# MLP of a streaming encoder layer: from five blocks of 416 columns to four of 512 prompt rows, with the 32 sample rows multiplied on their own

## The chip, the cores and the metric

The kernel runs on one core of one Trainium2 chip. The metric is the device time of one execution in microseconds (us). TensorE (PE in the rows) multiplies; VectorE (DVE), ScalarE (ACT) and GpSimd (POOL) work elementwise; SyncE (SP) issues most of the loads.

## What is computed

One layer of an encoder: an RWKV branch and a band attention branch share an input projection and are merged into the residual `x`; then follows the part that this change is about, and a last norm. There are 2048 prompt rows and 32 sample rows; each group has its own modulation vectors, and both share all weights, in float32.

```python
h2 = modulate(x, P["norm_mlp_g"][l], sh2, sc2)        # rms_norm(x, g) * (1 + sc2) + sh2
x = x + g2 * (jnp.square(jax.nn.relu(h2 @ P["w_ff1"][l])) @ P["w_ff2"][l])
...
y = rms_norm(x, final_norm_g)
# D_MODEL = 1024, D_FF = 4096; w_ff1 (1024, 4096), w_ff2 (4096, 1024)
```

## The kernel before, in words

The stages run one after the other, each as a block of its own: constants, modulation vectors, first norm, input projection with RWKV, attention, merge (`build_merge`), and last `build_mlp`, which this change rewrites. Everything is kept turned: channels on the 128 partitions, rows of the sequence along the free axis. Stage before stage, x lies in memory as `x2T` with 2080 columns, the 2048 prompt rows and behind them the 32 sample rows.

**Products.** A float32 product is made from two parts of each operand: `hi` is the value rounded to float32r (ScalarE, `ACT.Copy` into a float32r tile) and `lo` is the rest (VectorE, a subtraction). `split_products` (L1640) issues, for each slice of 128 of the inner axis, three matmuls hi·hi, hi·lo and lo·hi into one PSUM bank, with 128x128 of weights as the stationary operand and 416 columns of x as the moving one. The transposes and the sums of squares (a product with ones) are plain float32 matmuls.

**Blocks and units.** `build_mlp` takes x in NB = 5 blocks of BW = 416 columns. The last block holds 384 prompt columns and the 32 sample columns, so the modulation is applied in two pieces in every block (`PIECES`), the second one with vectors copied from `k.tail`. A block has 64 units of 24 matmuls; each unit reads one strip of 1024x128 of weights. Units 0 to 31 make the hidden rows (one tile of 128 each, f = 0..31); units 32 to 63 make the output in groups of four (m = 0..7, quarter q = 0..3 of the inner 4096), adding the quarters of one m in PSUM. So all 32 hidden tiles, hi and lo, are kept for a block (`hidden_hi`, `hidden_lo`, 32 x 416 each).

**Order on the engines.** Each engine has its own program, walked unit by unit. SP loads strips into `ff_raw`, four deep: strip s waits until `ff_lo` of strip s-4 is made (L2072, L2073). ScalarE makes `ff_hi` of strip u+1 (L2052), relu of unit u into `hidden` (L2094) and `hidden_hi` of unit u-1 (L2099). VectorE makes `ff_lo` of strip u+1 (L2056), squares the hidden tile (L2153), makes `hidden_lo` (L2156), and in the second half adds the gated output to x (L2162). `ff_hi` and `ff_lo` are two deep, so those of unit u+1 are made while unit u is multiplied.

**Work between.** The final norm of the block before and the norm of the next one are spread over the units by two tables. `final_at`: squares in units 1 to 8, sum by TensorE in unit 10, root and reciprocal in unit 11, the scaled y in 12 to 19, four groups of eight transposes in 21, 23, 25 and 27, each then copied by ScalarE to the one tile `y_rows` and stored. `next_at` does the same for the norm and h2 of the next block in the second half. At unit 29 VectorE waits for the last transposes and copies `x_next` to `x_now` (`move`, L2143). On SP the load of the following `x_next` stands behind strip 32 and waits for that copy, and the strips behind it in the queue wait with it. For block 1 the norm stands before the first unit, and for block 5 the final norm stands behind the last one; nothing covers these two.

The middle three blocks are one loop in the program, the first and last are written out.

Of the kernel before, what the change touches and what calls it, by code (L numbers as in the profile page):

```python
# [16 lines left out]
F32 = mybir.dt.float32  # L17
# [4 lines left out]
ds = bass.ds  # L22
# [1821 lines left out]
SUBS = [(0, P), (P, P), (2 * P, P), (SPLIT_AT, DEC)]  # L1844


class Mlp:
# [4 lines left out]
    def __init__(self, ctx, nc, k):  # L1852
        self.k = k

        def sb(name, shape, dt=F32):
            return ctx.enter_context(nc.sbuf_tensor(name, shape, dt))

        def sem(name):
            return ctx.enter_context(nc.semaphore(name))
        self.raw = sb("ff_raw", [P, 4, KD, P])  # L1860
        self.whi, self.wlo = sb("ff_hi", [P, 2, KD, P], F32R), sb("ff_lo", [P, 2, KD, P], F32R)
        self.hhi, self.hlo = sb("h2_hi", [P, KD, BW], F32R), sb("h2_lo", [P, KD, BW], F32R)
        self.uhi, self.ulo = sb("hidden_hi", [P, FF_T, BW], F32R), sb("hidden_lo", [P, FF_T, BW], F32R)
        self.r = sb("hidden", [P, 2, BW])
        self.xa, self.xn = sb("x_now", [P, KD, BW]), sb("x_next", [P, KD, BW])
        self.sq = sb("squares2", [P, 2, BW])
        self.acc = sb("squares_added", [P, BW])
        self.nrm = sb("norms", [P, BW])
        self.h = sb("h2", [P, 2, BW])
        self.yo = sb("y_rows", [P, D])  # L1870
        self.cur = sb("tail_now", [P, 2, 24])
        self.ones = sb("ones", [P, P])
        self.ps = [ctx.enter_context(nc.psum_tensor(f"ff_ps{j}", [P, 512], F32)) for j in range(2)]
        self.pn = [ctx.enter_context(nc.psum_tensor(f"norm_ps{j}", [P, 512], F32)) for j in range(2)]
        self.pt = [ctx.enter_context(nc.psum_tensor(f"rows_ps{j}", [P, D], F32)) for j in range(2)]
        self.w_loaded = [sem(f"ff_loaded{j}") for j in range(4)]
        self.x_loaded = sem("x2_loaded")
        self.y_stored = sem("y_stored")
        u = list(range(UNITS))
        self.hi_s, self.lo_s = Steps(ctx, nc, "ff_hi_made", u), Steps(ctx, nc, "ff_lo_made", u)  # L1880
        self.mm_s = Steps(ctx, nc, "ff_products", u)
        self.relu_s, self.uhi_s = Steps(ctx, nc, "relu", range(FF_T)), Steps(ctx, nc, "hidden_hi_made", range(FF_T))
        self.sq_s, self.ulo_s = Steps(ctx, nc, "hidden_squared", range(FF_T)), Steps(ctx, nc, "hidden_lo_made", range(FF_T))
        self.x_s = Steps(ctx, nc, "x3", ["moved"] + list(range(KD)))

        ks = list(range(KD))
        self.n_sq, self.f_sq = Steps(ctx, nc, "next_squares", ks), Steps(ctx, nc, "final_squares", ks)
        self.n_acc, self.f_acc = Steps(ctx, nc, "next_squares_added", ks[1:]), Steps(ctx, nc, "final_squares_added", ks[1:])
        self.n_pe, self.f_pe = Steps(ctx, nc, "next_sums", ["sum"]), Steps(ctx, nc, "final_sums", ["sum", "t0", "t1", "t2", "t3"])
        self.n_rms, self.f_rms = Steps(ctx, nc, "next_rms", ["rms"], base=1), Steps(ctx, nc, "final_rms", ["rms"], base=1)  # L1890
        self.n_dve = Steps(ctx, nc, "next_norm", ["vec", "rstd", ("n", 0)] + [x for j in ks[1:] for x in (("n", j), ("lo", j - 1))] + [("lo", KD - 1)], base=1)
        self.n_act = Steps(ctx, nc, "next_affine", [(s, j) for j in ks for s in ("h", "hi")], base=1)
        self.f_dve = Steps(ctx, nc, "final_norm", ["rstd"] + ks)
        self.f_act = Steps(ctx, nc, "final_rows", ["t0", "t1", "t2", "t3"])

    def strip(self, s):
        k = self.k
        if s < FF_T:
            return k.w_ff1.rearrange("(k p) n -> p k n", p=P)[:, :, s * P:(s + 1) * P]
        m, q = (s - FF_T) // 4, (s - FF_T) % 4  # L1900
        return k.w_ff2[q * D:(q + 1) * D, m * P:(m + 1) * P].rearrange("(k p) n -> p k n", p=P)


    def next_at(self, u):

        v = u - FF_T
        if 3 <= v < 3 + KD:
            yield "sq", v - 3
        if v == 12:
            yield "sum", 0  # L1910
        if v == 13:
            yield "mean", 0
        if 14 <= v < 14 + 2 * KD and v % 2 == 0:
            yield "h", (v - 14) // 2

    def final_at(self, u):
        if 1 <= u < 1 + KD:
            yield "sq", u - 1
        if u == 10:
            yield "sum", 0  # L1920
        if u == 11:
            yield "mean", 0
        if 12 <= u < 12 + KD:
            yield "y", u - 12
        if u in (21, 23, 25, 27):
            yield "t", (u - 21) // 2


def build_mlp(nc, k):
    with ExitStack() as ctx:  # L1930
# [4 lines left out]
        PIECES = ((0, SPLIT_AT, 0), (SPLIT_AT, BW, 1))  # L1935


        def next_sync(sp, b, turn):
            w.x_s.wait(sp, "moved", turn - 1)
            sp.dma_start(w.xn[:, :, :], x2T[:, :, ds(b * BW, BW)]).then_inc(w.x_loaded, 16)  # L1940

        def next_act(act, part, j, turn):
            if part == "sq":
                act.wait_ge(w.x_loaded, 16 * turn)
                if j >= 2:
                    w.n_acc.wait(act, max(j - 2, 1), turn)
                w.n_sq.done(act.activation(w.sq[:, j % 2, :], w.xn[:, j, :], ACT.Square), j)
            if part == "mean":

                w.n_pe.wait(act, "sum", turn)  # L1950
                if not isinstance(turn, int) or turn > 1:
                    w.f_dve.wait(act, KD - 1, turn - 2)
                w.n_rms.done(act.activation(w.nrm[:, :], w.pn[0][:, 0:BW], ACT.Sqrt, scale=1.0 / D, bias=k.eps[:, 0:1]), "rms")
            if part == "h":
                w.n_dve.wait(act, ("n", j), turn)
                for c0, c1, tail in PIECES:
                    scale = w.cur[:, 0, j:j + 1] if tail else k.gain2[:, j, 0:1]
                    shift = w.cur[:, 0, 8 + j:9 + j] if tail else k.mod[:, 24 + j, 0:1]
                    ins = act.activation(w.h[:, j % 2, c0:c1], w.h[:, j % 2, c0:c1], ACT.Identity, scale=scale, bias=shift)  # L1959
                w.n_act.done(ins, ("h", j))  # L1960
                w.n_act.wait(act, ("h", j), turn)
                w.n_act.done(act.activation(w.hhi[:, j, :], w.h[:, j % 2, :], ACT.Copy), ("hi", j))

        def next_dve(dve, part, j, turn, b):
            if part == "mean":
                w.n_dve.done(dve.tensor_copy(w.cur[:, 0, :].unsqueeze(1), k.tail[:, ds(b, 1), :]), "vec")
                w.n_rms.wait(dve, "rms", turn)
                w.n_dve.done(dve.reciprocal(w.nrm[:, :], w.nrm[:, :]), "rstd")
            if part == "h":
                w.n_dve.wait(dve, "rstd", turn)  # L1970
                if j >= 2:
                    w.n_dve.wait(dve, ("lo", j - 2), turn)
                w.n_dve.done(dve.tensor_tensor(w.h[:, j % 2, :], w.xn[:, j, :], w.nrm[:, :], ALU.mult), ("n", j))

                for i in ([j - 1] if j else []) + ([j] if j == KD - 1 else []):
                    w.n_act.wait(dve, ("hi", i), turn)
                    w.n_dve.done(dve.tensor_tensor(w.hlo[:, i, :], w.h[:, i % 2, :], w.hhi[:, i, :].bitcast(F32), ALU.subtract), ("lo", i))

        def next_pe(pe, part, j, turn):
            if part == "sum":  # L1980
                w.n_acc.wait(pe, KD - 1, turn)
                w.n_pe.done(pe.matmul(w.pn[0][:, 0:BW], w.ones[:, :], w.acc[:, :], start=True, stop=True), "sum")  # L1982

        def next_pool(pool, part, j, turn):
            if part == "sq" and j:
                w.n_sq.wait(pool, j, turn)
                if j >= 2:
                    w.n_acc.wait(pool, j - 1, turn)
                before = w.sq[:, 0, :] if j == 1 else w.acc[:, :]
                w.n_acc.done(pool.tensor_tensor(w.acc[:, :], before, w.sq[:, j % 2, :], ALU.add), j)  # L1990


        def final_act(act, part, j, turn, rows):
            if part == "sq":
                w.x_s.wait(act, KD - 1, turn)
                if j >= 2:
                    w.f_acc.wait(act, max(j - 2, 1), turn)
# [35 lines left out]
        def final_pool(pool, part, j, turn):  # L2033
            if part == "sq" and j:
                w.f_sq.wait(pool, j, turn)
                if j >= 2:
                    w.f_acc.wait(pool, j - 1, turn)
# [264 lines left out]
```

## Time and profile before

| what | value |
|---|---|
| runs of the kernel | 4221.31, 4227.38 (median), 4232.47 us |
| the profiled execution's own time | 4230.03 us |
| its span, first to last instruction | 4228.3 us |
| TensorE busy | 3868.8 us (91%), 33480 matmul records |
| VectorE, ScalarE, GpSimd busy | 42%, 29%, 10% |
| mean granted TensorE clock over the span | 0.959 of full speed |

The times of single rows come from the one profiled execution. Its own time is 0.06% above the median of the runs. A matmul's record lasts from its start until its result is out, so neighbours overlap and the mean of one record is longer than the distance between two of them; the distance is found by dividing a stretch by its count. A plain float32 matmul leaves two records, a float32r matmul and a transpose one.

### The profile page before, as it was taken

How to read it: one execution, taken by the hardware profiler on the slowest of the kernel's cores; microseconds unless marked ns; L12 is line 12 of the kernel's file. 1: busy time of each engine (PE TensorE's matmuls, PEld its weight loads, DVE VectorE, ACT ScalarE, POOL GpSimd, SP SyncE). 2: the span in 40 equal slices, each digit the busy share in tenths (PEclk: the TensorE clock that was granted, in tenths of full speed). 3: DMA queues.
4: the chain of work that ended last, by engine and by line, in shares of the span. 5: the costliest groups of instructions: out<-in, count | busy, mean ns of one | idle time of the engine just before them, and what ended most of it. 6: DMA issues, size and time to landing. Idle time of an engine off the chain costs nothing. (4 is left out here: it accounts for less than half of the span.)

```text
span 4228.3 us, 79422 instructions
## 1 busy us (share of the span) xinstructions
PE 3868.8 (91%) x33480; PEld 3560.2 (84%) x33480; DVE 1792.4 (42%) x3073; ACT 1247.2 (29%) x2111; POOL 419.6 (10%) x331
## 2 busy tenths in 40 slices
PE   6699989999999999963996999699999999999997
PEld 2399978988888888852665999699999999999996
DVE  2633323333433343433885333353443544544532
ACT  2311112221222222111664121343443443433432
POOL 1310111111111111110000000001000000010000
PEclk9899999999999999985997999899999999999998
DMA  6622111111111111105004333344353353343442
GB/s 202 209 67 73 66 53 60 58 47 47 61 58 45 47 57 41 37 17 183 21 17 142 118 113 100 103 125 124 112 146 116 111 147 116 115 137 115 120 121 70
DMA packets 558426, 393.00 MB, mean 93 GB/s; under 512 B 25072, under 2 KB 547976, under 8 KB 557072
## 3 DMA queue, kind: packets, MB, share of 16 engines
q1 hardware_dynamic: 510016, 328.80, 26.2%
q10 hardware_dynamic: 48080, 59.46, 4.0%
q8 instruction: 249, 4.08, 0.4%
q14 instruction: 81, 0.66, 0.1%
HBM read 306.86 MB, written 81.34 MB: 92 GB/s over the span
## 5 line engine op out<-in xcount | busy, mean ns | idle before, releaser
L544 PE MATMUL proj_ps<-h_hi,w_hi 128*128 128x416 f32 x1680 | 603.9, 359 | 14.9 <-POOL w_lo L529 14.6
L544 PE MATMUL proj_ps<-h_hi,w_lo 128*128 128x416 f32 x1680 | 600.0, 357 | 0.0
L544 PE MATMUL proj_ps<-h_lo,w_hi 128*128 128x416 f32 x1680 | 596.2, 355 | 0.0
L2056 DVE TENSOR_TENSOR ff_lo<-ff_raw,ff_hi 128x1024 fp32r<-128x1024 f32 x320 | 394.5, 1233 | 443.4 <-ACT ff_hi L2052 438.5
L1640 PE MATMUL ff_ps<-h_hi,ff_hi 128*128 128x416 f32 x1280 | 453.0, 354 | 24.9 <-DVE ff_lo L2056 23.7
L2052 ACT ACTIVATE ff_hi<-ff_raw 128x1024 fp32r<-128x1024 f32 x320 | 337.9, 1056 | 436.9 <-PE ff_ps L1640 411.3
L1640 PE MATMUL ff_ps<-hidden_hi,ff_hi 128*128 128x416 f32 x1280 | 450.7, 352 | 5.1 <-DVE ff_lo L2056 5.1
L1640 PE MATMUL ff_ps<-hidden_hi,ff_lo 128*128 128x416 f32 x1280 | 452.4, 353 | 0.0
L1640 PE MATMUL ff_ps<-h_hi,ff_lo 128*128 128x416 f32 x1280 | 452.2, 353 | 0.0
L1640 PE MATMUL ff_ps<-h_lo,ff_hi 128*128 128x416 f32 x1280 | 447.5, 350 | 0.0
L1640 PE MATMUL ff_ps<-hidden_lo,ff_hi 128*128 128x416 f32 x1280 | 447.4, 350 | 0.0
L544 PEld LDWEIGHTS proj_ps<-h_hi,w_hi 128*128 128x128 f32 x1680 | 315.5, 188 | 27.8 <-issue 17.5
L544 PEld LDWEIGHTS proj_ps<-h_lo,w_hi 128*128 128x128 f32 x1680 | 316.3, 188 | 16.8 <-issue 9.7
L544 PEld LDWEIGHTS proj_ps<-h_hi,w_lo 128*128 128x128 f32 x1680 | 315.6, 188 | 12.7 <-issue 3.2
L1640 PEld LDWEIGHTS ff_ps<-h_hi,ff_hi 128*128 128x128 f32 x1280 | 240.7, 188 | 32.2 <-DVE ff_lo L2056 22.0
L1640 PEld LDWEIGHTS ff_ps<-hidden_hi,ff_hi 128*128 128x128 f32 x1280 | 240.7, 188 | 8.4 <-DVE ff_lo L2056 6.5
L1640 PEld LDWEIGHTS ff_ps<-hidden_lo,ff_hi 128*128 128x128 f32 x1280 | 241.0, 188 | 4.6 <-issue 0.6
L1640 PEld LDWEIGHTS ff_ps<-h_lo,ff_hi 128*128 128x128 f32 x1280 | 241.0, 188 | 4.5 <-issue 0.6
L1640 PEld LDWEIGHTS ff_ps<-h_hi,ff_lo 128*128 128x128 f32 x1280 | 240.5, 188 | 1.6
L1640 PEld LDWEIGHTS ff_ps<-hidden_hi,ff_lo 128*128 128x128 f32 x1280 | 240.5, 188 | 1.5
L2153 DVE TENSOR_TENSOR hidden<-hidden 128x416 f32<-128x416 f32 x160 | 94.7, 592 | 273.1 <-ACT hidden L2094 273.1
L2094 ACT ACTIVATE hidden<-ff_ps 128x416 f32<-128x416 f32 x160 | 82.8, 518 | 413.4 <-PE ff_ps L1640 413.4
(286 smaller groups left out, 5914.6 us busy)
## 6 DMA issues: line engine op xcount, KB each, us to landing
ff_raw<-in_w_ff SPq DMA_DIRECT2D x320, 512.0 KB, 4.0
keep_proj<-proj_out ACTq DMA_DIRECT2D x140, 208.0 KB, 1.9
ada_w<-in_w_ada SPq DMA_DIRECT2D x24, 1024.0 KB, 6.0
w_raw<-in_w_in SPq DMA_DIRECT2D x42, 512.0 KB, 4.2
gates<-keep_proj SPq DMA_DIRECT2D x80, 208.0 KB, 2.5
keep_proj<-proj_out SPq DMA_DIRECT2D x70, 208.0 KB, 1.9
rows_mixed<-keep_proj SPq DMA_DIRECT2D x16, 896.0 KB, 6.1
x_then_x<-keep_xT SPq DMA_DIRECT2D x40, 208.0 KB, 2.4
```

Of the source, the lines that this page charges most:

```text
L544: mm = pe.matmul(self.ps[u][:, 0:BW], w[:, par, kk, :], a[:, kk, cols], start=(kk == 0 and j == 0), stop=(kk == KD - 1 and j == 2))
L1640: mm = pe.matmul(out, w(i), x(kt), start=(first and i == 0 and j == 0), stop=(last and i == n - 1 and j == 2))
L2052: w.hi_s.done(act.activation(w.whi[:, s % 2], w.raw[:, s % 4], ACT.Copy), s)
L2056: w.lo_s.done(dve.tensor_tensor(w.wlo[:, s % 2], w.raw[:, s % 4], w.whi[:, s % 2].bitcast(F32), ALU.subtract), s)
L2094: w.relu_s.done(act.activation(w.r[:, u % 2, :], w.ps[u % 2][:, 0:BW], ACT.Relu), u)
L2153: w.sq_s.done(dve.tensor_tensor(w.r[:, u % 2, :], w.r[:, u % 2, :], w.r[:, u % 2, :], ALU.mult), u)
```

## The change

The blocks become NBLK = 4 of MW = 512 prompt columns; every matmul of `split_products` in the MLP has 512 moving columns. The unit order is the new list `ORDER`: 16 hidden tiles, output quarter 0, 8 hidden tiles, quarter 1, 8 hidden tiles, quarters 2 and 3. An output unit is closed in PSUM by itself, and VectorE adds it to x: 32 additions in a block for 8 before. Only two quarters of hidden tiles are kept. The two x tiles take turns instead of being copied, and the next x is loaded behind strip 26. `y_rows` has two tiles. Squares 0 to 6 of the final norm of a block move into its own units 57 to 63. The loops are written out. The last block's tail pieces go.

The 32 sample rows are done beside block 1: after each of its units, eight plain float32 matmuls with the sample rows as stationary operand (128x32) and the raw strip as moving one (128x128), the output of slice kt at the 32 partitions of column group kt % 4, so that each group adds up two slices. For a hidden unit ScalarE copies the four partial sums, TensorE turns them, VectorE adds them up and makes relu and square. In block 1 a strip of `ff_raw` is free only after these products. The sample's closing work (eight transposes, gate, norm, eight transposes, store) stands in units 0 to 7 of block 2.

```diff
+NBLK, MW = 4, 512
+QT_ = 8
+ORDER = [(1, f) for f in range(16)] + [(2, 0, m) for m in range(KD)] + [(1, f) for f in range(16, 24)] + [(2, 1, m) for m in range(KD)] + [
+    (1, f) for f in range(24, 32)] + [(2, q, m) for q in (2, 3) for m in range(KD)]
...
-        self.uhi, self.ulo = sb("hidden_hi", [P, FF_T, BW], F32R), sb("hidden_lo", [P, FF_T, BW], F32R)
-        self.xa, self.xn = sb("x_now", [P, KD, BW]), sb("x_next", [P, KD, BW])
-        self.yo = sb("y_rows", [P, D])
+        self.uhi, self.ulo = sb("hidden_hi", [P, 2, QT_, MW], F32R), sb("hidden_lo", [P, 2, QT_, MW], F32R)
+        self.x = sb("x_blocks", [P, 2, KD, MW])
+        self.yo = sb("y_rows", [P, 2, D])
...
+def mlp_events(t, u):
+    if t >= 2:
+        if u == 0:
+            yield "f", "sq", KD - 1, t - 1
+        if u == 2:
+            yield "f", "sum", 0, t - 1
+        if u == 3:
+            yield "f", "mean", 0, t - 1
+        if 4 <= u < 4 + KD:
+            yield "f", "y", u - 4, t - 1
+        if u in (13, 15, 17, 19):
+            yield "f", "t", (u - 13) // 2, t - 1
+    if t < NBLK:
+        if 36 <= u < 36 + KD:
+            yield "n", "sq", u - 36, t + 1
+        if u == 45:
+            yield "n", "sum", 0, t + 1
+        if u == 46:
+            yield "n", "mean", 0, t + 1
+        if 48 <= u < 48 + KD:
+            yield "n", "h", u - 48, t + 1
+    if 57 <= u:
+        yield "f", "sq", u - 57, t
...
             @block.sync
-                        if s == FF_T and after:
-                            next_sync(sp, b + 1, turn + 1)
+                sp.dma_start(w.sx[:, :, :], x2T[:, :, SEQ:NT]).then_inc(w.sx_loaded, 16)
+                sp.dma_start(x_of(1), x2T[:, :, 0:MW]).then_inc(w.x_loaded, 16)
...
+                        if s >= 4:
+                            w.lo_s.wait(sp, s - 4, t)
+                            if t == 1:
+                                w.smm_s.wait(sp, s - 4, 1)
...
+                        if s == 26 and t < NBLK:
+                            w.f_pe.after(sp, "t3", t - 1)
+                            sp.dma_start(x_of(t + 1), x2T[:, :, t * MW:(t + 1) * MW]).then_inc(w.x_loaded, 16)
...
             @block.tensor
+                def sample_unit(u):
+                    g = hidden(u - 1)
+                    if g is not None:
+                        w.sev_s.wait(pe, g, 1)
+                        if g >= 2:
+                            w.sred_s.wait(pe, g - 2, 1)
+                        w.sturn_s.done(pe.transpose(w.turned[(u - 1) % 2], w.se[:, g % 2, :], k.ident[:, :]), g)
+                    sample_freed(pe, u - 2)
...
+                    for kt in range(KD):
+                        c = kt % 4
+                        left = w.sh[:, kt, :] if x[0] == 1 else w.su[:, QT_ * x[1] + kt, :]
+                        mm = pe.matmul(w.parts[u % 2][c * DEC:(c + 1) * DEC, :], left, w.raw[:, u % 4, kt, :], start=(kt < 4), stop=(kt >= 4))
+                    w.smm_s.done(mm, u)
...
+                        if t == 2 and u == 3:
+                            w.s_dve.wait(pe, "fsum", 1)
+                            w.s_pe.done(pe.matmul(w.sums, w.ones[:, :], w.sacc[:, :], start=True, stop=True), "fsum")
```

## Rows read from the trace of the kernel before

**Rows 1.** The page: the span, and the chain that ended last, by engine.

```profile
span 4228.3 us, 79422 instructions
...
PE 33%; DMA 1%; DVE 1%; ACT 1%; issue 0%; POOL 0%; POOLq 0%; DVEq 0%; SPq 0%; ACTq 0%
```

**Rows 2.** Busy time by windows: MLP before its first product, products, behind the last.

```profile
core 0: us, PE busy (x) PEld busy (x) DVE busy (x) ACT busy (x) POOL busy (x), PEclk, DMA share, GB/s
2660.44:2701.68 41.24, 2.07 (x4) 0.50 (x3) 14.39 (x23) 19.69 (x36) 7.42 (x7) 0.54 0.35 97
2701.68:4190.98 1489.30, 1477.63 (x7824) 1454.54 (x7824) 676.26 (x835) 572.91 (x822) 76.51 (x56) 1.00 0.42 121
4190.98:4228.30 37.32, 8.12 (x34) 6.19 (x34) 8.12 (x11) 8.86 (x13) 7.42 (x7) 0.57 0.12 46
```

**Rows 3.** The chain in order of time, blocks 4 and 5: start us, us, what.

```profile
3739.45 10.00 DMA ff_raw<-in_w_ff
...
3944.77 0.70 PE norm_ps L2024 x2
...
3951.68 2.66 DVE norms L2015
...
3996.57 0.87 PE rows_ps L2030 x8
...
4041.09 149.88 PE ff_ps L1640 x792
```

**Rows 4.** TensorE's timeline right after the first product: start us, us of one.

```profile
2702.54 0.55 PE L1640 MATMUL ff_ps<-h_hi,ff_lo 128*128 128x416 f32 x1
...
2704.27 0.55 PE L1640 MATMUL ff_ps<-h_lo,ff_hi 128*128 128x416 f32 x1
```

**Rows 5.** Busy time by windows, the same stretch: its granted clock (0.50).

```profile
2702.50:2704.50 2.00, 2.00 (x7) 1.89 (x7) 0.26 (x1) 0.00 (x0) 0.00 (x0) 0.50 0.68 196
```

**Rows 6.** Timeline, plain float32 matmuls: 256 columns; 128 columns; 128 in two column groups.

```profile
31.14 3.62 PE L246 MATMUL mod_ps<-ada_w,silu_c 128*2 128x256 f32 x16 [1.42 <-DMA ada_w<-in_w_ada]
...
720.72 1.16 PE L1066 MATMUL wkv_two<-rows_mixed,g_up 128*128 128x128 f32 x8
...
2050.16 1.31 PE L1556 MATMUL att_ps<-probs_turned,v_rows 128*64 128x128 f32 x20
```

**Rows 7.** Timeline at two changes of the array's tiling, 128x128 to 64x64 and back.

```profile
735.99 0.35 PE L544 MATMUL proj_ps<-h_hi,w_hi 128*128 128x416 f32 x1
736.26 0.19 PEld L1077 LDWEIGHTS wkv_ps<-solve,pair_ones 64*64 64x64 f32 x4 [0.28 <-issue]
736.26 1.08 PE L1077 MATMUL wkv_ps<-solve,pair_ones 64*64 64x512 f32 x4
737.27 0.19 PEld L544 LDWEIGHTS proj_ps<-h_lo,w_hi 128*128 128x128 f32 x1 [0.81 <-issue]
737.27 0.46 PE L544 MATMUL proj_ps<-h_lo,w_hi 128*128 128x416 f32 x1
...
737.56 0.35 PE L544 MATMUL proj_ps<-h_hi,w_lo 128*128 128x416 f32 x1
```

**Rows 8.** The chain in order of time before the first product.

```profile
2664.39 7.14 DMA x_next<-keep_x2T
...
2672.61 1.07 POOL squares_added L1990
...
2681.63 1.74 PE norm_ps L1982 x2
...
2684.03 2.76 DVE norms L1968
```

**Rows 9.** The chain in order of time behind the last product.

```profile
4200.64 1.09 POOLq L2067
4201.78 1.77 PE norm_ps L2024 x2
...
4211.65 1.98 PE rows_ps L2030 x8
4213.65 1.03 ACT y_rows L2008
4214.70 2.62 DMA out<-y_rows
...
4224.92 1.01 ACT y_rows L2008
```

More of the change, by code:

```diff
@@ L1876, in __init__ @@
+        self.turned = [self.pt[1][:, j * 512:j * 512 + P] for j in range(2)]
+        self.sums = self.pt[1][:, 0:DEC]
         self.w_loaded = [sem(f"ff_loaded{j}") for j in range(4)]
[L1877 to L1882, printed above, removed]
@@ L1934, in build_mlp @@
         GF = VROW["final_norm_g"]
[L1935 to L1990, printed above, removed]
@@ L2033, in final_pool @@
[L2033 to L2037, printed above, removed]
-                before = w.sq[:, 0, :] if j == 1 else w.acc[:, :]
-                w.f_acc.done(pool.tensor_tensor(w.acc[:, :], before, w.sq[:, j % 2, :], ALU.add), j)
-        def rows_of(b):
-            def rows(c0, n):
-                if isinstance(b, int) and b == NB - 1 and c0 == SPLIT_AT:
-                    return k.y_sample
-                return k.y_prompt[ds(b * BW + c0, n), :]
-            return rows
@@ L2067, in build_mlp, with used, sample_freed, hidden @@
+        def used(eng, u, t):
+            if u < 0:
+                u, t = u + UNITS, t - 1
+            w.mm_s.after(eng, u, t)
+        def sample_freed(eng, u):
+            if u >= 0:
+                if ORDER[u][0] == 1:
+                    w.sev_s.wait(eng, ORDER[u][1], 1)
+                else:
+                    w.sadd_s.wait(eng, ORDER[u][1:], 1)
+        def hidden(u):
+            return ORDER[u][1] if u >= 0 and ORDER[u][0] == 1 else None
         with nc.Block() as block:
@@ new lines, in sample_square @@
+                def sample_square(name, before=None):
+                    w.s_act.done(act.activation(w.ssq[:, :, :], w.sx[:, :, :], ACT.Square), name)
+                act.wait_ge(w.sx_loaded, 16)
+                sample_square("sq")
+                w.s_pe.wait(act, "sum", 1)
+                w.s_act.done(act.activation(w.snrm[:, :], w.sums, ACT.Sqrt, scale=1.0 / D, bias=k.eps[:, 0:1]), "rms")
+                for e in MLP_FIRST:
+                    event(*e)
+                make_hi(0, 1)
@@ new lines, in _ @@
+                        if t == 2 and u == 7:
+                            w.s_pe.wait(act, "rows", 1)
+                            w.s_act.done(act.activation(w.yo[0:DEC, 1, :], w.pt[1][0:DEC, :], ACT.Copy), "rows")
+                            w.s_act.wait(act, "rows", 1)
+                            act.dma_start(k.y_sample, w.yo[0:DEC, 1, :]).then_inc(w.sy_stored, 16)
+                        if t == 2 and u == 13:
+                            act.wait_ge(w.sy_stored, 16)
+                        for e in mlp_events(t, u):
+                            event(*e)
@@ L2127, in _, with event @@
-                for part, j in FIRST:
-                    next_pool(pool, part, j, 1)
-                each_block(pool, body)
-                for part, j in LAST:
-                    final_pool(pool, part, j, NB)
+                def event(which, part, j, t):
+                    if part == "sq" and j:
+                        sq, acc = (w.n_sq, w.n_acc) if which == "n" else (w.f_sq, w.f_acc)
+                        sq.wait(pool, j, t)
+                        if j >= 2:
+                            acc.wait(pool, j - 1, t)
+                        before = w.sq[:, 0, :] if j == 1 else w.acc[:, :]
+                        acc.done(pool.tensor_tensor(w.acc[:, :], before, w.sq[:, j % 2, :], ALU.add), j)
@@ L2226, in declare @@
+                        if t == 2 and u == 6:
+                            w.s_dve.wait(pe, "yg", 1)
+                            for i in range(KD):
+                                mm = pe.transpose(w.pt[1][0:DEC, i * P:(i + 1) * P], w.sx[:, i, :], k.ident[:, :])
+                            w.s_pe.done(mm, "rows")
+                        for e in mlp_events(t, u):
+                            event(*e)
+                for e in MLP_LAST:
+                    event(*e)
 def declare(nc, arrays):
```

486 lines of the change are left out of this document (277 added, 209 removed).

## The prediction

> **What bounds it.** I read the page first: the chain that ended last is TensorE for 33% of the span, 1395 us, and nothing else has more than 1% [rows 1]; all earlier stages end before it and are not touched. The windows cut the MLP in three [rows 2]: 41.2 us from the merge's last matmul to the first product, 1489.3 us of products in which TensorE is busy for 99%, and 37.3 us behind them. The chain in order of time shows what TensorE's time is made of [rows 3]: 792 products in 149.88 us, 0.1892 us each. There are 5 x 64 x 24 = 7680 of them, 1453 us. Eight sums of squares inside the stretch at 0.70 and 16 groups of eight transposes at 0.87 add 5.6 and 14.0. The remaining 16.7 us are waits and the slow start: the reciprocal of a norm (2.66 us) ahead of `ff_lo` costs about 1.2 us in each of four blocks, the load of the next x in front of the strips makes one strip late in each of four blocks (a 10.00 us landing, of which 1 to 2.6 us show), and the copy of x in unit 29 some 0.4 us in each of five [rows 3]. So the change has to pay in product time, in the two ends that nothing covers, or in these waits.
>
> **1. Products of 512 columns for products of 416.** 4 x 64 x 24 = 6144 products. How long is one? The trace has no float32r product with 512 columns, so this is the step that I must bound. At the lower of the two clock levels, 1.2 GHz (granted clock 0.50, [rows 5]), five distances take 1.73 us, 0.346 us each [rows 4], which is 416 columns at one a cycle. At 2.4 GHz the same product would then take 0.173, but takes 0.189: it runs at 2.2 columns per ns. Plain float32, which takes two cycles a column in each record, does reach its rate: 16 records in 3.62 us, less 0.38 for the last, are 0.216 for 256 columns, against 0.213 at 2.4 GHz, so 2.4 ns are a fixed price [rows 6]. What holds the float32r product back by 16 ns either grows with the columns or does not. Upper bound, all of it in proportion: 0.1892 x 512/416 = 0.2329. All of it fixed: 0.2133 + 0.0159 = 0.2292. Lower bound, as efficient as the float32 record: 0.2133 + 0.0024 = 0.2157. I take 0.232, close to proportion: a fixed delay of 16 ns has no reason to be absent at the low clock, whereas a limit near 2.2 columns per ns is never reached at 1.2. That gives 6144 x 0.232 = 1425 us, **28 us less**.
> The Trainium skill, in TensorE: Matmul & The Clock Gate, section Back-to-back issue gap, puts a warm matmul at N/2.4 + 2.5 ns. For 416 columns that says 176 ns, and the rows say 189, so the trace doesn't bear it out for this type. Were it to hold at 512, the sum would be 1325 us, 128 less.
>
> **2. Sums and transposes between the products.** Three blocks are followed by a norm of each kind instead of four: 6 sums at 0.70 x 512/416 = 0.86 and 12 groups of transposes at 0.87 make 15.6 for 19.6, **4 less**.
>
> **3. Waits in the product stretch.** The copy of x goes, and the load of the next x stands behind strip 26, when the buffer has long been free. It is 2048 KB; 1664 took 7.1 us [rows 8], so it lands in some 9, and strip 27 behind it is needed three units (17 us) later: hidden. In block 1 the strips also wait for the sample's products, which leaves them about two units, 12 us, still more than the load. The reciprocal grows to 3.4 us, but a unit grows from 4.54 to 5.57, so its wait stays near 1 us, now twice per block for three blocks. With the slow start I book 9 us for 16.7, **8 less**. Elementwise widths grow by a quarter and VectorE gets 96 more additions in all, of about 0.8 us; per unit of 5.57 us VectorE then has at most some 3.5 and ScalarE 3. If that cover were gone (another quarter of a unit on either), each unit would pay.
>
> **4. The sample's products, beside block 1.** They are all added to TensorE's path, since nothing else can run on it meanwhile. Each unit has eight matmuls, 16 records of 128 columns. One record of 128 columns takes (1.16 - 0.28 - 0.10)/7 = 0.111 us after the first. With two column groups, 20 records take 1.31 us, less 0.27 for the last, and 0.05 for a longer first step: ten pairs, 0.109 a pair [rows 6]. So two groups do run at the same time and each keeps its own pace; with four I take four records per 0.109, thus 4 x 0.109 = 0.44 us. Bounds: 0.44, and 16 x 0.111 = 1.78 without any overlap; if only two of four overlap it is 0.87. To this come two changes of the tiling per unit [rows 7]. Going in, 0.27 us from the last wide product to the next start instead of 0.19, and then the loading of small weights, some 0.03 to 0.05: 0.12. Coming back, the last 512-column record lies 0.427 before its end and the next start some 0.09 beyond that, and the first product is then followed only after 0.29 us instead of 0.19: 0.20. A unit costs 0.76 us, 64 of them 48.6. With 32 single transposes at 0.11 it is **52 us more**.
> The Trainium skill, in TensorEngine Tiling (Array Packing), section Key Properties, says that changing the tiling mode drains the engine, and that tiles work independently. It speaks against a change that switches 128 times; the rows above put that at 20 us, and by them alone is it booked.
> The copies, additions and relus of the sample are 32x128 or smaller, at about 0.2 to 0.3 us, and lie beside the products.
>
> **5. The sample's closing work.** 16 transposes and a sum, 2 us of TensorE in block 2. Behind unit 3 TensorE waits for VectorE's sum of squares; VectorE makes it only after relu, square and `hidden_lo` of unit 3 (0.5, 0.7, 0.7 and 0.4 us with their handovers), so about 3 us pass, and what queues behind is only unit 4. **5 more**.
>
> **6. Before the first product.** The load grows and has a small one in front (1024 pieces of 128 bytes): 2 us. Seven additions on GpSimd, one per 1.20 us, grow by 0.27 each: 2.0. The sum (1.74), root and reciprocal (2.76) grow by a quarter: 1.1 [rows 8]. The affine step loses its second piece: eight times 0.1 back. The sample's own norm is small and done before the big load lands. **4 more**.
>
> **7. Behind the last product.** Squares 0 to 6 have moved in front, so six of seven GpSimd additions leave the path: 6 x 1.20 + ScalarE's waits, 8.5 less. Sum, reciprocal and the eight scalings grow by 2.3 together. The row copies no longer wait 2.62 us for the store of the one before, three times [rows 9]; TensorE's transposes (about 1.75 us a group at the low clock) now set the pace: 6.2 less. **12 less**.
>
> **Sum**: -28 - 4 - 8 + 52 + 5 + 4 - 12 = +9 us. Against the profiled execution's own 4230.0 that is 4239. That execution stood 2.7 us above the median of the runs, so I forecast 4237, which is 0.2% above the median. A measurement of this kernel tells a change from none above about 0.3%, 12.7 us. So the forecast is no measurable change, leaning to slower.
>
> **Rivals.**
> A. *The 512-column product is efficient.* 0.216 instead of 0.232 us gives 98 us less: 4139. For it: the same rate is reached by float32 [rows 6]. Against it: 416 columns miss their rate by 16 ns only at the high clock. A weaker form, a fixed delay (0.2292), gives 17 less: 4220, within 0.3%.
> B. *Slower: only two column groups overlap.* The mechanism is in step 4: each unit of block 1 then takes 0.87 instead of 0.44 for its small matmuls, 64 x 0.43 = 28 us more, 4265. It decides from about 0.50 us on: there 4 us more put the total above the bound. For it: no row has more than two groups at once. Against it: in the two-group rows neither is slowed by the other.
> C. *Slower still: no overlap,* 1.78 us a unit: 86 us more, 4323. Against it: the pairs.
> D. *The waits go nowhere:* a late strip in block 1 (its buffers are held longer) or a longer wait behind unit 3; 5 to 10 us more, 4245. That the sample's work isn't done, or done twice, can't be: it is 512 matmuls more in the program.
>
> **Chances.** My sum with errors of some 8 us in the small steps: 0.55, of which a good part lies above the bound of 0.3% already. The fixed delay: 0.10. A: 0.12. B: 0.15. C: 0.03. D, as a shift of the others: 0.05. Slower by over 0.3%: 0.17 (my sum) + 0.15 + 0.03 + 0.03 = 0.38. Faster by over 0.3%: 0.12 and most of the fixed delay with a low price of the sample, 0.20 in all. Within: 0.42. The range leaves out A and C and takes in the fixed delay with 15 us less for the small steps (4200) and B with 12 more (4280).
>
> **What would show it.** TensorE's distance between products in blocks 2 to 4: 0.232 right, under 0.225 wrong and rival A. In block 1, the time from a unit's last wide product to the next unit's first: 0.76 us; 1.2 is rival B, 2.1 is C. Four weight loads and four records starting within some 30 ns of each other show the overlap. No wait on `ff_raw` on ScalarE. A wait of about 3 us behind unit 3 of block 2. From the merge's last matmul to the first product 45 us, behind the last product 25. The prediction is wrong if the product distance or the block-1 step is off by more than a tenth, since these two carry 80 of the 100 us that are moved.

## The result, and the profile after

The kernel after takes 4213.87 us (median of 8 runs, 4210.1 to 4215.41), the kernel before, run beside it, 4231.35 (8 runs, 4221.31 to 4236.92): a ratio of 0.9958, 95% interval 0.9947 to 0.9969. That is 17.5 us faster, where I forecast 9 us slower than the profiled execution. The time lies inside the range that I gave, and on the other side of no change.

The windows of the MLP after, cut at the merge's last matmul, the first product, the first product of block 2, the last product and the end (compare [rows 2]; the fields are those of [rows 2]):

```profile
2661.69:2707.58 45.89, 3.03 (x6) 1.01 (x5) 18.51 (x27) 20.60 (x30) 8.84 (x7) 0.55 0.35 99
2707.58:3114.43 406.85, 406.85 (x2594) 313.23 (x2594) 175.32 (x272) 124.19 (x192) 21.48 (x13) 1.00 0.30 87
3114.43:4186.00 1071.57, 1065.37 (x4736) 878.37 (x4732) 485.39 (x548) 357.90 (x475) 57.63 (x35) 1.00 0.35 103
4186.00:4212.40 26.40, 8.45 (x36) 6.33 (x34) 9.49 (x10) 5.41 (x6) 1.26 (x1) 0.61 0.20 79
```

In front of the first product 4.7 us are added (45.89 for 41.24). From the first product's start to the last one's, by the trace's start times, it is 1478.3 us for 1488.9, and behind that 26.5 for 37.7. Together the MLP is 17.1 us shorter in the two traces; the stages before it, whose code is the same, end 1.2 us later, so the two profiled executions are 15.9 us apart, and the medians 17.5.

The chain in order of time at the end of block 1, at the start of block 2 and in the middle of it (the answer to [rows 3]):

```profile
3113.93 0.57 PE rows_ps L2282 x16
3114.50 5.71 PE ff_ps L1640 x24
3120.21 0.88 PE rows_ps L2310 x8
3121.09 10.89 PE ff_ps L1640 x48
3131.98 0.86 PE norm_ps L2254 x2
3132.84 5.50 PE ff_ps L1640 x24
...
3140.29 0.53 DVE sample_squares_added L2171
...
3140.86 0.63 PE rows_ps L2314 x2
3141.49 17.76 PE ff_ps L1640 x72
...
3222.69 10.90 PE ff_ps L1640 x48
3233.59 0.87 PE rows_ps L2262 x8
3234.47 141.47 PE ff_ps L1640 x624
```

Undisturbed, 48 products take 10.90 us. That is **0.2267 us** for a product of 512 columns (the 624 between the last transposes and the next sum take 141.47: 0.2267 again). I had put 0.232 in the sum. The wait for the sample's closing sum is there too, 2.9 us behind unit 3 of block 2. TensorE stood still for 2.5 us of it, and behind that its granted clock was 0.50 for a while:

```profile
3140.70:3144.10 3.40, 3.24 (x9) 2.67 (x10) 3.40 (x3) 0.30 (x1) 0.00 (x0) 0.50 0.00 0
```

The products there start 0.426 us apart. The 72 behind the sum take 17.76 us where 72 x 0.2267 are 16.3: 1.4 us that my sum did not hold.

TensorE's timeline, first behind the very first product and then at the end of a hidden unit of block 1, where `x16` stands for sixteen records that overlap:

```profile
2708.18 0.63 PE L1640 MATMUL ff_ps<-h_lo,ff_hi 128*128 128x512 f32 x1
2708.60 0.63 PE L1640 MATMUL ff_ps<-h_hi,ff_lo 128*128 128x512 f32 x1
2709.03 0.63 PE L1640 MATMUL ff_ps<-h_hi,ff_hi 128*128 128x512 f32 x1
...
3006.52 0.39 PE L1640 MATMUL ff_ps<-h_hi,ff_lo 128*128 128x512 f32 x1
3006.75 0.27 PE L2272 MATMUL rows_ps<-identity,sample_parts 128*128 128x128 f32 x1
3006.95 0.65 PE L2282 MATMUL rows_ps<-ff_raw,sample_h 128*32 128x128 f32 x16
3007.53 0.50 PE L1640 MATMUL ff_ps<-h_hi,ff_hi 128*128 128x512 f32 x1
3007.86 0.40 PE L1640 MATMUL ff_ps<-h_lo,ff_hi 128*128 128x512 f32 x1
```

The first three stand at the low clock, 0.426 us apart: 512 columns at 1.2 GHz. The others show a visit to the sample's tiling. The single starts behind the `x16` (the trace's start times) come as four at once, 6 to 7 ns apart; the next four begin 0.134 us after the first four did, then 0.109 and 0.109. All four column groups run side by side. The first wide product behind them is followed after 0.33 us instead of 0.23. A unit of block 1 takes 6.28 us without a transpose and 6.36 with one, for 5.44 elsewhere.

### The profile page after: what moved, and what is told of

Its sections match the earlier page's. It is cut to its first block and busy times, and to the rows that moved or that the text cites. A ratio compares the mean times of both kernels' runs of the same rounds, so it can differ in the third digit from the quotient of the medians.

```text
span 4212.4 us, 77282 instructions
## 1 busy us (share of the span) xinstructions
PE 3868.0 (92%) x32984; PEld 3301.2 (78%) x32984; DVE 1781.9 (42%) x3060; ACT 1154.2 (27%) x1942; POOL 417.7 (10%) x317
## 5 line engine op out<-in xcount | busy, mean ns | idle before, releaser
L1640 PE MATMUL ff_ps<-h_hi,ff_hi 128*128 128x512 f32 x1024 | 406.8, 397 | 21.0 <-DVE ff_lo L2144 21.0
L1640 PE MATMUL ff_ps<-hidden_hi,ff_hi 128*128 128x512 f32 x1024 | 403.8, 394 | 1.8 <-DVE ff_lo L2144 1.8
L1640 PE MATMUL ff_ps<-h_hi,ff_lo 128*128 128x512 f32 x1024 | 400.1, 391 | 0.0
L1640 PE MATMUL ff_ps<-h_lo,ff_hi 128*128 128x512 f32 x1024 | 399.8, 390 | 0.0
L1640 PE MATMUL ff_ps<-hidden_lo,ff_hi 128*128 128x512 f32 x1024 | 399.3, 390 | 0.0
L1640 PE MATMUL ff_ps<-hidden_hi,ff_lo 128*128 128x512 f32 x1024 | 398.8, 389 | 0.0
L2031 ACT ACTIVATE ff_hi<-ff_raw 128x1024 fp32r<-128x1024 f32 x256 | 270.5, 1057 | 395.3 <-PE ff_ps L1640 389.2
L2144 DVE TENSOR_TENSOR ff_lo<-ff_raw,ff_hi 128x1024 fp32r<-128x1024 f32 x256 | 316.5, 1237 | 122.7 <-ACT ff_hi L2031 122.5
L2205 DVE TENSOR_TENSOR hidden<-hidden 128x512 f32<-128x512 f32 x128 | 88.6, 692 | 364.0 <-ACT hidden L2089 364.0
L2215 DVE SCALAR_TENSOR_TENSOR x_blocks<-ff_ps,modulation,x_blocks 128x512 f32<-128x512 f32 x128 | 96.1, 751 | 327.5 <-PE ff_ps L1640 327.5
```

Of the source, the lines that this page charges most:

```text
L1640: mm = pe.matmul(out, w(i), x(kt), start=(first and i == 0 and j == 0), stop=(last and i == n - 1 and j == 2))
L2031: w.hi_s.done(act.activation(w.whi[:, s % 2], w.raw[:, s % 4], ACT.Copy), s)
L2144: w.lo_s.done(dve.tensor_tensor(w.wlo[:, s % 2], w.raw[:, s % 4], w.whi[:, s % 2].bitcast(F32), ALU.subtract), s)
L2205: w.sq_s.done(dve.tensor_tensor(w.r[:, f % 2, :], w.r[:, f % 2, :], w.r[:, f % 2, :], ALU.mult), f)
L2215: w.x_s.done(dve.scalar_tensor_tensor(out=x_of(t)[:, m, :], in0=w.ps[u % 2][:, :], scalar=k.mod[:, 40 + m, 0:1], in1=x_of(t)[:, m, :], op0 ...
```

## The experiments

All ratios are to the kernel before. Differences between two kernels are given from their medians and, where small, from the MLP's part of the traces, since the stages before the MLP end between 2655.7 and 2667.6 us in the traces of these kernels with the same code.

**1. What is a product's time made of?** A look at other widths, start columns and numbers of weight columns:

```diff
+for i, wd in enumerate([496, 480, 464, 448, 432, 416, 400, 384, 368, 352, 336, 320, 304, 288, 272, 256, 240, 224, 208, 192, 160, 128]):
+    PROBE[2, 8 + 2 * i] = PROBE[2, 9 + 2 * i] = (wd, 0, 1)
...
+            off = 0 if whole else (step * (i % period) if period > 1 else step)
+            n = 512 if whole else wd
+            m = P if whole else cols
+            mm = pe.matmul(out[0:m, 0:n], w(i)[:, 0:m], x(i)[:, off:off + n], start=(i == 0 and j == 0), stop=(i == 7 and j == 2))
```

> The kernel after, in which 22 of a unit's 24 float32r products have another width, start column or number of weight columns, by pairs of units: block 2 widths from 496 down to 128, all starting at column 0; block 3 the slices of x start 8, 16, 32 or 64 columns further from slice to slice; block 4 fewer weight columns (96, 64, 32). These products are thus left out in part; the distance between two of them is read from the trace, the total says nothing. Theory 1, a fixed part: the distance is columns/2.4 plus 13.3 ns (226.7 at 512), so 213.3 at 480, 200.0 at 448, 173.3 at 384, 146.7 at 320, 120.0 at 256; 186.7 at 416 from column 0, and the 2.2 ns more of the kernel before come from where its slices start (each 1664 bytes behind the last): they return with a step of 32 columns. Theory 2, a rate: columns x 226.7/512, so 198.3 at 448, 170.0 at 384, 141.7 at 320, 113.3 at 256. If the fixed part is the loading of 128 weight columns at four a cycle, 64 weight columns give 220.0 and 32 give 216.7 at 512 columns; if it isn't, they stay at 226.7.

The mean distance of two starts within a unit, in ns, worked out from the trace's start times (granted clock 1.00):

```
columns, x from 0   512    496    480    464    448    432    416    400    384    352    320    256
distance            226.7  220.1  216.7  210.0  202.7  195.7  188.5  180.1  173.3  161.1  146.7  119.8
over columns/2.4     13.3   13.4   16.7   16.7   16.0   15.7   15.2   13.4   13.3   14.4   13.4   13.1
368, 336 columns: 166.8, 153.8 (13.5, 13.8 over columns/2.4); 304, 288, 272: 137.8, 131.7, 125.4 (11.1, 11.7, 12.1)
240 to 192 columns: 111.7 to 112.2 whatever the width
416, x stepping by 32 columns: 190.1; 416, all from 16: 188.4; 512 with 96, 64, 32 weight columns: 230.1, 230.0, 231.7
```

At 256 columns the window of 16 distances that takes 1.92 us shows the 120 ns directly:

```profile
3297.53:3299.45 1.92, 1.92 (x18) 1.92 (x17) 1.48 (x2) 1.14 (x2) 0.71 (x1) 1.00 0.85 239
```

So it is nearly a fixed part, and no rate: half the columns still pay 13 ns. Theory 2 is out (113 at 256). But theory 1 holds only at some widths: between 416 and 480 the part is 15 to 17, between 272 and 304 it is 11 to 12, and for 416 from column 0 I had expected 186.7 and it is 188.5. Weights don't set it, since fewer weight columns make the product no shorter. From 240 columns down to 192 two products start 0.112 us apart whatever the width. The loading of 128 weight columns may set that pace; no run narrows the weights at these widths, so this is not shown. The last units of the series say nothing of the full clock. At 128 columns the distance is 213 ns, but the granted clock there is 0.50:

```profile
3344.00:3349.00 5.00, 5.00 (x25) 4.90 (x24) 2.91 (x4) 2.39 (x3) 0.00 (x0) 0.50 0.39 105
```


**2. The fixed part, in the time of a whole kernel.**

```diff
+            for cols in ((slice(0, 512),) if first or last else (slice(0, 256), slice(256, 512))):
+                mm = pe.matmul(out[:, cols], w(i), x(kt)[:, cols], start=first, stop=last)
```

> The kernel after, in which 22 of a unit's 24 products are made as two float32r matmuls of 256 columns each: the same arithmetic. The width run read 120.0 us-thousandths (ns) at 256 columns, that is 13.3 ns over columns/2.4, as at 512. Fixed part per product: 22 x 256 units x 13.3 ns = 75 us more than the kernel after, 4289. A rate (columns x 0.443 ns) would give no change, 4214. If two neighbours with the same weights cost no second fixed part, no change either.

4287.42 us, ratio 1.0135 (1.0115 to 1.0154), 73.6 more than the kernel after by the medians and 69.5 by the products' stretch of the traces. Its chain has 852 products on end, 46 to a unit:

```profile
3299.90 106.07 PE ff_ps L1872 x852
```

That is 5.73 us a unit for 5.44, 73 us over 256 units. A rate would have cost nothing. That two neighbours have the same weights spares little or nothing either.

**3. What the fixed part belongs to.** First the way in which products are issued:

```diff
+    if probe == "kinds_apart":
+        order = [(i, j) for j in range(3) for i in range(8)]
+    banks = {"two_banks": [out, more[0]], "two_banks_by_slice": [out, more[0]], "three_banks": [out, more[0], more[1]]}.get(probe, [out])
...
+        sl = 0 if probe == "one_slice" else i
+        wt = 0 if probe == "one_weight" else i
+        c = slice(16, 512) if probe == "late_columns" and 0 < n < 23 else slice(0, 512)
...
+        mm = pe.matmul(banks[b][:, c], w(wt), x(sl)[:, c], start=first, stop=bool(last))
```

> The kernel after, in which the products of units 20 to 33 of block 3 are issued in other ways, by pairs of units (what these units compute is then not the MLP's): into two PSUM banks in turn, two banks by slice, three banks in turn, the three kinds of product apart, one slice of x for all, one slice of weights for all, columns 16 to 512. The question is what the 13.3 ns over 512/2.4 are. If they are the hand-over from one product to the next in the same bank, two or three banks bring the distance to 213 to 216 ns. If they belong to reading x or the weights afresh, one slice for all does. If it is the sequence of three kinds, setting them apart does. Otherwise all stay at 226.7.

All of the first six stay at 226.7. The timeline of products into two banks, slice by slice:

```profile
3609.62 0.39 PE L1887 MATMUL ff_ps<-hidden_hi,ff_lo 128*128 128x512 f32 x1
3609.84 0.39 PE L1887 MATMUL rows_ps<-hidden_hi,ff_hi 128*128 128x512 f32 x1
3610.07 0.39 PE L1887 MATMUL rows_ps<-hidden_lo,ff_hi 128*128 128x512 f32 x1
```

Only the last form moved: 496 columns started at column 16 take 226.9, and from column 0 they had taken 220.1. Then the type of the operands, and whether it is x or PSUM whose start counts:

```diff
+            if kind == "bf16":
+                left, right = half[:, 1024:1152], half
+            if kind == "f32":
+                left, right = left.bitcast(F32), right.bitcast(F32)
...
+                mm = pe.matmul(out[:, co:co + n], left, right[:, cx:cx + n], start=False, stop=False)
```

> The kernel after, in which 22 of 24 products of units 20 to 43 of block 3 are of another kind or place, by pairs of units (what they compute is not the MLP's): bfloat16 operands at 512 and 416 columns, plain float32 at 512 and 416, and float32r with PSUM and x started at other columns (496 from 16, 480 from 32, 416 from 96, 384 from 128). If the 13.3 ns over columns/2.4 belong to float32r's four bytes, bfloat16 takes 213 to 216 ns at 512 and 173 to 176 at 416. If they belong to the change of weights, bfloat16 takes 226.7 and 189 as well. Plain float32: two records of 216 at 512 by the 2.4 ns of the rows before. For the start columns: e8_banks read 226.9 with both from 16 and e1_widths 220.1 with both from 0, so one of the two runs with only one of them moved should read 227 and the other 220.

Bfloat16 takes 215.8 ns at 512 columns and 175.8 at 416, 2.5 over columns/2.4 at both. Seven of them take 1.67 us, 0.38 of it the last one's:

```profile
3597.21 1.67 PE L1885 MATMUL ff_ps<-sample_out_parts 128*128 128x512 bf16 x7
```

The bfloat16 products all read one slice and one set of weights; for float32r neither of the two alone had changed the distance in the run before. Plain float32 takes 429.2 ns at 512 columns and 349.2 at 416 for each of its two records, and so 858 and 698 for a product:

```profile
3629.41 1.02 PE L1885 MATMUL ff_ps<-h_hi,ff_hi 128*128 128x512 f32 x2
3630.27 1.02 PE L1885 MATMUL ff_ps<-h_lo,ff_hi 128*128 128x512 f32 x2
```

I had expected 216 a record, and that was wrong: the 0.216 of [rows 6] were for 256 columns, two cycles of 2.4 GHz a column. Over two cycles a column it is 2.5 ns in both. So among the three kinds the 13 ns and their changes belong to float32r alone.

For 496 columns, PSUM from 16 gives 220.0 and x from 16 gives 226.9: there it is where x is read from that counts. (480 columns: PSUM from 32 gives 216.4, as from 0; x from 32 gives 217.8 and 220.0.) These pairs don't part it quite: both readings of 220 at 496 columns are from units that read `h`, both of 227 from units that read `hidden`. The two tiles read alike at 480 columns from 0 (216.7 and 216.4), so that is an unlikely cause. At 416 and 384 columns, with other starts, two units of the same form differ by up to 3 ns, as much as any effect there. Which property of reading a float32r operand costs 13 ns at 512 columns and 11 to 17 at others stays open.

The Trainium skill, in TensorE: Matmul & The Clock Gate, section Back-to-back issue gap, puts a warm matmul at N/2.4 + 2.5 ns. For bfloat16 the runs agree to the tenth (215.8 and 175.8); for float32r no width agrees.

**4. The price of the sample, whole and in parts.** The sample's MLP left out:

```diff
-                        if t == 1:
-                            sample_unit(u)
...
-                            w.s_pe.done(pe.matmul(w.sums, w.ones[:, :], w.sacc[:, :], start=True, stop=True), "fsum")
```

> The kernel after without the sample's products, copies, transposes and sums (its two norms' first part and the store stay; the sample rows' MLP is left out). If block 1 pays 0.90 us for each of its 64 units, as the distance of its units says (6.34 against 5.44 us), and the closing work in block 2 another 5 us, the time falls by 62 us, to about 4152. Rival: the units of block 1 are longer for another reason (late strips, VectorE, the load behind strip 26): it falls by less than 45.

4153.04, ratio 0.9816 (0.98 to 0.9833): 60.8 less by the medians, and 57.9 less between the first and the last product, 53.5 of them in block 1 and 4.4 in block 2. The rival is out. Next, two column groups for four:

```diff
-                        c = kt % 4
+                        c = kt % 2
```

> The kernel after with the sample's eight matmuls of a unit on two column groups instead of four (slice kt at group kt mod 2, four slices added up in each). My step 4: four groups run side by side and a round of records costs 0.109 us whatever the number of groups, so eight rounds for four: 0.436 us more per unit, 28 us more in all, ratio to the kernel after 1.0066. Rival B, that only two of the four ran side by side: no change. Rival C, no overlap: no change either.

4242.06, ratio 1.0026 (1.0015 to 1.0038), 28.2 more. The chain of this kernel in block 1:

```profile
2832.88 5.66 PE ff_ps L1640 x24
2838.54 1.00 PE rows_ps L2286 x16
```

The visit takes 1.00 us for 0.57 (3113.93 in the chain of the kernel after): 0.107 for each round more, and the product behind it comes a little sooner. So four groups do run side by side, and rivals B and C are out by the time too. Last, half as many visits:

```diff
-                        if t == 1:
+                        if t == 1 and u % 2:
                             sample_unit(u)
...
+                    for v in (u - 1, u):
```

> The kernel after, with the sample's matmuls of two units together behind every second unit: the same products, transposes, copies and sums, but 32 visits to the small tiling instead of 64. A unit without a transpose pays 0.84 us, of which four rounds at 0.109 are the products; the other 0.40 us are the way in and out. If that belongs to the visit, 32 x 0.40 = 13 us less, 4201. Rival: it belongs to the products themselves (their weights and their first round): no gain. Other rival: a strip is held a unit longer and comes late, at worst in each pair, which costs more than the 13 us.

4200.02, ratio 0.9931 (0.9914 to 0.9947): 13.9 less than the kernel after, and 13.9 by the products' stretch of the two traces. Block 1 has only 12.2 of these (394.6 us for 406.9), 0.38 a visit spared. The other 1.6 are in block 2: this trace has the same wait for the sample's sum, but the granted clock stayed at 1.00 behind it. The window behind that wait, and the chain of this kernel in block 1:

```profile
3121.90:3125.30 3.40, 3.39 (x16) 2.86 (x17) 3.40 (x2) 0.15 (x1) 0.00 (x0) 1.00 0.02 5
...
2935.16 1.01 PE rows_ps L2292 x32
2936.17 11.10 PE ff_ps L1640 x48
```

Two units cost 12.11 us here and 2 x 6.28 = 12.56 before, so a visit spared is worth 0.45 here, and 0.35 where transposes stand. Nearly half of what the sample pays in a unit (0.84 us) is the way in and out.

**5. A version that beats both.** First the two kinds of wait that the stretch still had are taken out of the kernel with pairs:

```diff
-                        if t == 2 and u == 3:
+                        if t == 2 and u == 4:
                             w.s_dve.wait(pe, "fsum", 1)
...
+                        w.n_dve.done(dve.reciprocal(w.nrm[:, cols], w.nrm[:, cols]), ("rstd0", "rstd")[j])
```

> The kernel with the sample's matmuls in pairs (e4_pairs), and two waits of the stretch taken out: the sample's closing sum of squares stands one unit later (behind unit 4 of block 2; the steps behind it one or two units later), where VectorE has long made its input, and each reciprocal of a norm beside products is made in two halves of 256 columns in two neighbouring units (the y of a block one unit later for it). The kernel after waits 2.9 us for the sum and 1.08 us behind four of the reciprocals. If these waits lie on TensorE's path alone: 2.9 + 4 x 1.08 = 7 us less than e4_pairs, 4193, ratio to before about 0.991. Rival: the halves only move the wait (VectorE is then full in two units): no gain from them, 4197.

4192.41, ratio 0.9907 (0.9888 to 0.9926), 7.6 less than with pairs; the products' stretch is 7.8 shorter, 3.9 in block 2 (the sum and one reciprocal), 2.4 in block 3 and 1.2 in block 4 (two reciprocals and one). In its chain the sum in block 2 (L2331) now follows the products at once:

```profile
3122.02 10.93 PE ff_ps L1640 x48
3132.94 0.14 PE rows_ps L2331 x2
3133.08 21.95 PE ff_ps L1640 x96
```

Then the visits by fours:

```diff
-        self.raw = sb("ff_raw", [P, 4, KD, P])
+        self.raw = sb("ff_raw", [P, 6, KD, P])
...
-                        if t == 1 and u % 2:
+                        if t == 1 and u % 4 == 3:
                             sample_unit(u)
```

> The kernel of e5_all with the sample's matmuls of four units together behind every fourth unit, for which ff_raw is six deep instead of four; products, transposes, copies and sums are the same. From 64 to 32 visits of the small tiling the time fell by 13.9 us in both the medians and the traces, 0.43 us a visit. 16 visits less at the same price: 7 us less than e5_all, 4185.5, ratio to before 0.989. Rival: with visits of some 1.9 us the parts' copies on ScalarE and sums on VectorE (eight small ones at a time, behind waits for the whole visit) delay the next weights, and the gain is 3 us or less.

4186.81, ratio 0.9893 (0.9874 to 0.9912), 5.6 less than `e5_all` and 4.8 by the stretch. I had expected 7, at 0.43 a visit; at the 0.38 of block 1 it is 6. The chain gives 23.86 us for four units of the second kind, 0.36 less than two pairs (2 x 12.11), and where transposes stand 24.31 for 24.76. So a visit spared is worth about as much as before; most of what is missing stands in two places, the first four units (0.4 us longer than in `e5_all`) and one late `ff_lo`.

```profile
2925.73 21.98 PE ff_ps L1640 x96
2947.72 1.88 PE rows_ps L2301 x64
```

It is the fastest here of the kernels that do the whole computation, 44.5 us (about 1.1%) below the one before.

**6. The end.** Both parts of my step 7 undone for the last block:

```diff
-    if 57 <= u:
+    if 57 <= u and t < NBLK:
         yield "f", "sq", u - 57, t
...
+                        if t == NBLK and j:
+                            act.wait_ge(w.y_stored[(j - 1) % 2], 16 * (2 * (t - 1) + (j - 1) // 2 + 1))
```

> The kernel after with the two parts that shorten its end undone, for the last block alone: squares 0 to 6 of the last final norm stand behind the last product again, and each copy of 128 output rows waits for the store of the one before. My step 7: six GpSimd additions and ScalarE's waits, here of 512 columns, 1.27 us plus some 0.13 each, and three waits for a store less TensorE's own pace: 8.5 + 6.2, so 15 us more, 4229. Rival: the end is set by something else (transposes at the low clock, the last store) and one of the two costs nothing: 8 us or less.

4222.33, ratio 0.9977 (0.9967 to 0.9986): 8.5 more by the medians, 5.8 by the MLP's part of the traces, and not 15. The traces don't place the 2.7 us between the two. The chain shows why (its last product starts at 4182.82):

```profile
4179.57 1.30 POOL squares_added L2132
...
4186.06 1.31 PE norm_ps L2256 x2
...
4200.00 2.67 DMA out<-y_rows
```

The sum starts 3.24 us behind the last product, as in the kernel after (3.23). ScalarE has nothing to do in the last unit, so the squares run ahead into it wherever the order puts them. All that is lost behind the last product are the three waits for a store, 5.2 us. What kept six additions behind the last product of the kernel before must then be their wait for the last slice of x, which the diff changes as well:

```diff
-                w.x_s.wait(act, KD - 1, turn)
+                w.x_s.wait(act, j, turn)
```

> The kernel before with one number changed: each square of the final norm waits for its own slice of x (x3, slice j) and no longer for the last slice. The kernel after has this too, and with the squares put back behind the last product it still had only one addition left there (e7_tail). Theory: this wait alone kept six additions of 1.20 us behind the last product of the kernel before; in units 1 to 8 of the other blocks nothing changes. So 7 to 8 us less than before, 4224, ratio 0.998, and one addition behind the last product in the trace. Rival, my step 7: the place in the order of ScalarE is what counts; the squares still start behind the last product, no change.

4223.78, ratio 0.9983 (0.9973 to 0.9993), 7.5 less, and 7.0 by the MLP's part of the traces. Here the last product starts at 4198.53. Five of the seven additions start before it, a sixth 0.3 us behind it (I had expected it before), and only the seventh must wait for it:

```profile
4191.93 1.26 POOL squares_added L2039
...
4198.83 1.07 POOL squares_added L2039
...
4200.32 1.10 POOLq L2067
4201.47 1.20 PE norm_ps L2024 x2
```

So 7.5 of the 17.5 us are to be had in the old kernel by one number.

## Why the prediction was wrong

**Step 1 is the one that failed.** It took a product of 512 columns as 0.232 us, "close to proportion", because "a fixed delay of 16 ns has no reason to be absent at the low clock". The product takes 0.2267, and the 6144 of them 1393 us for 1425: 32 us, which is more than the whole miss (17.1 less in the traces for 9 more is 26). The width run and the halves show that the delay is nearly fixed, however it comes about, although it is absent at the low clock in the kernel after as well: its first products stand 0.426 us apart. My figure for "all of it fixed" (0.2292) was also too high, for a second reason. The old width is a bad one: 416 columns lose 15.6 ns in the kernel before, 512 lose 13.3. The trace of before holds float32r products with 416 columns only, so it could not tell the two readings apart; I should have kept both as equals, and did not: I gave the fixed delay 0.10. My sign for being wrong was also too wide: a product distance off by a tenth would have been 140 us, and the 2.3% by which it was off were the 32. Worked out anew, the products are 58 us shorter, for 28 in my sum: 49152 columns less (20.5 us; the sample's 32 columns in 1536 products), 1536 products less at 13.3 ns (20.5), and another 2.2 ns for each of the 7680 old products (17).

**Step 2** holds: a group of transposes stands with 0.87 us, a sum with 0.86. **Step 3** was nearly right. No load shows, and four visible reciprocals cost 1.08 us each; with steps 1, 4 and 5 at their measured values, 10.4 us are left for steps 2 and 3, for 12 booked.

**Steps 4 and 5** together were 57 us, and the stretch without the sample is 57.9 shorter (53.5 for 52 in block 1, 4.4 for 5 in block 2). A unit was put at 0.76 plus transposes, 0.815 on the mean, and takes 0.84 without and 0.92 with one. The four groups overlap as assumed. The rest lies in the way back: behind the first product the next ones are mostly 231 to 240 ns apart. The wait in block 2 was 2.9 for 3, and the low clock behind it, 1.4 us, stood in no step. A visit to the other tiling costs 0.38 us by the pairs beside its own work (12.2 us for 32 visits in block 1). The Trainium skill, in TensorEngine Tiling (Array Packing), section Key Properties, says that a change of mode drains the engine. The price of 0.38 us a visit is in line with that; the draining itself no trace here shows.

**Step 6** was right, 4.7 for 4. **Step 7** had the right size, 11.2 for 12, and a wrong cause in part: not the place of the squares but the slice for which they wait (7.5 us), and then the second tile for rows (5.2).

Of the rivals, the weaker form of A, a fixed delay, was the case. That its time (4220) came so near to 4214 is in part luck: the product was another 15 us shorter than in it, some 5 us went back in the other steps and the stages before, and the kernel before stood 4 us higher beside the kernel after (4231.35) than in the runs that I forecast from (4227.38). A itself (0.216) holds for bfloat16, not here. B and C are excluded by the two-group run. Of D the trace shows no late strip, and behind unit 3 only the 1.4 us of the low clock.

## What to carry to other kernels

A price read at one width has two readings, fixed or by column, and where a change alters the width by nearly a quarter over 6000 matmuls that choice is the forecast: work out both ends as full cases, and ask at once which half of the change lives on it. Work that visits another tiling of the array pays for the visit (here about 0.4 us) nearly what it pays for itself (0.44): gather it, if memory lets its inputs wait. When a diff moves a step and also changes what it waits for, the wait may be the whole gain.

## What the hardware did that I had not expected

- Float32r pays 13.3 ns over columns/2.4 at 512 columns and 11 to 17 at others, bfloat16 2.5. Plain float32 takes two cycles a column in each of its two records and 2.5 ns more (429.2 ns a record at 512). At the low clock float32r pays nothing (0.426 us at 512).
- That part changes with the column from which x is read: 496 columns take 220.0 ns from column 0 and 226.9 from column 16, and PSUM's start did not matter at 496 and 480 columns.
- From 240 columns down to 192 a product with 128 weight columns takes 0.112 us whatever its width, at the full clock.
- Behind the same wait of TensorE (2.5 us) the granted clock fell to 0.50 in the trace of the kernel after, which cost 1.4 us, and stayed at 1.00 in that of the kernel with pairs.
